# Mixture-of-experts results gated and added onto the residual rows in DRAM by accumulating scatters, with a plain norm as the finish

### What is the reference?

```python
def rmsnorm(x, g):
    return x * lax.rsqrt(jnp.mean(x * x, axis=-1, keepdims=True) + EPS) * g

def reference(x, ...):
    x = x + hybrid_mixer(rmsnorm(x, norm_mix_g), ...)          # called x2 in the kernel
    h = rmsnorm(x, norm_ffn_g)                                 # h2_rows
    # per token t: the two chosen experts e1, e2 with gates g1, g2
    # y_e = (silu(h @ w1[e]) * (h @ w3[e])) @ w2[e]
    x = x + g1 * y_e1 + g2 * y_e2
    return rmsnorm(x, final_g)                                 # float32 throughout
```

### What does the change do?

`project_out` also stores each tile of x2 to a DRAM tensor `sum_rows`. `route` also works out a gate for every slot: the gates are split into three bf16 parts and placed by 48 more small matmuls. ScalarE multiplies each expert's result by the slot's gate as it copies it out of PSUM. GpSimd's scatter adds onto the token's row of `sum_rows` instead of writing a row of `y_rows`, and each scatter waits for the one before it. `finish` loads `sum_rows` in eight tiles, all issued at once, and norms them in place; its loops are unrolled, and ScalarE takes the mean and the root in one instruction.

```diff
 def store_h2(t, s):                                        # project_out
+    sp.wait_ge(added, RING + t + 1)
+    sp.dma_start(sum_tiles[ds(t, 1)].rearrange("a p d -> p (a d)"), row(x2, t)).then_inc(summed, DMA)
     sp.wait_ge(h2_done, t + 1)
...
 # route, ScalarE and TensorE
+            act.wait_ge(gates_ready, 1)
+            act.activation(slot_gate[:, :], ps[:, 4, 0:BLOCKS], ACT.Copy)
...
+            pe.wait_ge(parts_ready, 1)
+            for part in range(GATE_PARTS):
+                for j in range(TOPK * TT):
+                    last = pe.matmul(ps[:, 4, 0:BLOCKS], at_slot[:, j, :], in_block_gate[:, part, j, :],
+                                     start=part == 0 and j == 0, stop=part == GATE_PARTS - 1 and j == TOPK * TT - 1)
+            last.then_inc(gates_ready, 1)
...
 # route, VectorE, behind in_block_tile and ahead of passed
+            flat_gates = gates[:, :, :].rearrange("p k t -> p (k t)")
+            then(dve.tensor_copy(gate_parts[:, 0, :], flat_gates))
+            then(dve.tensor_tensor(gate_rest[:, 0, :], flat_gates, gate_parts[:, 0, :], ALU.subtract))
+            then(dve.tensor_copy(gate_parts[:, 1, :], gate_rest[:, 0, :]))
+            then(dve.tensor_tensor(gate_rest[:, 1, :], gate_rest[:, 0, :], gate_parts[:, 1, :], ALU.subtract))
+            then(dve.tensor_copy(gate_parts[:, 2, :], gate_rest[:, 1, :]))
+            for part in range(GATE_PARTS):
+                ins = dve.tensor_tensor(in_block_gate[:, part, :, :], in_block[:, :, :],
+                                        bc(gate_parts[:, part, :], [P, TOPK * TT, BLOCKS], 2), ALU.mult)
+            ins.then_inc(parts_ready, 1)
...
 def scatter(n):                                            # experts
     s = n % RING
     pool.wait_ge(y_ready, n + 1)
-    pool.indirect_dma_start(out=y_rows, out_offset=bass.IndirectOffsetOnAxis(ap=scatter_dst[:, n:n + 1], axis=0),
-                            in_=y_out[:, s, :], in_offset=None, bounds_check=TOPK * SEQ - 1, oob_is_err=False).then_inc(scattered[s], DMA)
+    if n > 0:
+        pool.wait_ge(scattered[1 - s], DMA * ((n + 1) // RING))
+    pool.indirect_dma_start(out=sum_rows, out_offset=bass.IndirectOffsetOnAxis(ap=gather_src[:, n:n + 1], axis=0),
+                            in_=y_out[:, s, :], in_offset=None, bounds_check=SEQ - 1, oob_is_err=False,
+                            compute_op=ALU.add).then_inc(scattered[s], DMA)
...
-    act.activation(y_out[:, n % RING, :], banks(ps, 5, 2), ACT.Copy).then_inc(y_ready, 1)
+    act.activation(y_out[:, n % RING, :], banks(ps, 5, 2), ACT.Copy, scale=slot_gate[:, n:n + 1]).then_inc(y_ready, 1)
...
 # finish, after the change
+        total = sb("total", [P, TT, D])
+        @block.sync
+        def _(sp):
+            for t in range(TT):
+                load(sp, t)                                # total[:, t, :] <- sum_tiles[t]
+            for t in range(TT):
+                sp.wait_ge(scaled, t + 1)
+                sp.dma_start(out_tiles[t], total[:, t, :]).then_inc(stored, DMA)
...
+        @block.scalar
+        def _(act):
+            act.dma_start(gain_row[:, :], gain.rearrange("(a d) -> a d", a=1).to_broadcast([P, D])).then_inc(gain_loaded, DMA)
+            act.wait_ge(eps_set, 1)
+            act.activation(root[:, 0:1], eps[:, :], ACT.Sqrt).then_inc(warmed, 1)
+            for t in range(TT):
+                act.wait_ge(loaded[t], DMA)
+                act.activation(squares[:, :], total[:, t, :], ACT.Square, accum_out=sum_sq[:, t:t + 1]).then_inc(squared, 1)
+                act.wait_ge(squared, t + 1)
...
+                act.activation(root[:, t:t + 1], sum_sq[:, t:t + 1], ACT.Sqrt, bias=eps[:, :], scale=1.0 / D).then_inc(root_done, 1)
...
+            for t in range(TT):
+                dve.wait_ge(root_done, t + 1)
+                dve.reciprocal(rstd[:, t:t + 1], root[:, t:t + 1]).then_inc(rstd_done, 1)
+                dve.wait_ge(rstd_done, t + 1)
+                dve.scalar_tensor_tensor(out=total[:, t, :], in0=total[:, t, :], scalar=rstd[:, t:t + 1], in1=gain_row[:, :],
+                                         op0=ALU.mult, op1=ALU.mult).then_inc(scaled, 1)
```

More of the change, by code:

```diff
@@ L75 @@
 UNUSED = 1 << 16
+GATE_PARTS = 3
 Constants = namedtuple("Constants", "ident ident_bf ones tri tri_after tri_before causal_bf")
@@ L1618, in _, with project_out @@
                     dve.tensor_tensor(out, gate[:, s, 0, :], gate[:, s, 1, :], ALU.add).then_inc(added, 1)
-def project_out(nc, c, ps, w_out, x, merged, x2, gain, w_group, b_group, w_expert, b_expert, h2_rows, logits):
+def project_out(nc, c, ps, w_out, x, merged, x2, gain, w_group, b_group, w_expert, b_expert, h2_rows, sum_rows, logits):
     W_RING = 3
@@ L1671, in project_out @@
         h2_tiles = h2_rows.rearrange("(t p) d -> t p d", p=P)
+        sum_tiles = sum_rows.rearrange("(t p) d -> t p d", p=P)
+        summed = sem("x2_stored")
         block = ctx.enter_context(nc.Block())
@@ L1725, in _ @@
                 sp.wait_ge(stored[s], DMA * (TT // RING) + DMA)
+            sp.wait_ge(summed, DMA * TT)
         @block.scalar
@@ L1838, in _, with route @@
             logit(TT - 1, 1)
-def route(nc, c, ps, logits, gates, gather_src, scatter_dst, over_expert, weights):
+def route(nc, c, ps, logits, gates, slot_gate, gather_src, over_expert, weights):
     with ExitStack() as ctx:
@@ L1864, in route @@
         in_block_tile = sb("in_block_tile", [P, TOPK * TT, BLOCKS], BF16)
+        gate_parts = sb("gate_parts", [P, GATE_PARTS, TOPK * TT], BF16)
+        gate_rest = sb("gate_rest", [P, GATE_PARTS, TOPK * TT])
+        in_block_gate = sb("in_block_gate", [P, GATE_PARTS, TOPK * TT, BLOCKS], BF16)
+        source_i = sb("source_i", [P, BLOCKS], I32)
         row_of = sb("row_of", [P, BLOCKS])
@@ L1913, in route @@
         table_ready = sem("table_ready")
+        parts_ready = sem("gate_parts_ready")
+        gates_ready = sem("slot_gates_ready")
         block = ctx.enter_context(nc.Block())
@@ L2062, in _ @@
                                           op0=ALU.add, op1=ALU.add))
-            then(dve.tensor_copy(scatter_dst[:, :], source_f[:, :]))
-            dve.tensor_scalar(gather_src[:, :], scatter_dst[:, :], UNUSED + SEQ - 1, None, ALU.bitwise_and)
+            then(dve.tensor_copy(source_i[:, :], source_f[:, :]))
+            dve.tensor_scalar(gather_src[:, :], source_i[:, :], UNUSED + SEQ - 1, None, ALU.bitwise_and)
 UP_WAVES = 4
@@ L2117, in load_first_waves, with experts @@
         weights.load(sp, q)
-def experts(nc, c, ps, weights, h2_rows, y_rows, gather_src, scatter_dst):
+def experts(nc, c, ps, weights, h2_rows, sum_rows, slot_gate, gather_src):
     UP = range(UP_WAVES)
@@ L2371, in _, with overflow @@
                     down(n - 1)
-def overflow(nc, c, ps, w1, w3, w2, h2_rows, y_rows, gather_src, scatter_dst, over_expert):
+def overflow(nc, c, ps, w1, w3, w2, h2_rows, sum_rows, slot_gate, gather_src, over_expert):
     with ExitStack() as ctx:
@@ L2386, in overflow @@
         w2_sb = sb("over_w2", [P, FT, D])
-        index = sb("over_index", [P, 2], I32)
+        index = sb("over_index", [P, 1], I32)
         x_rows = sb("over_x", [P, D])
@@ L2436, in body @@
             def body(b):
-                pool.tensor_copy(index[:, 0:1], gather_src[:, ds(NE + b, 1)])
-                pool.tensor_copy(index[:, 1:2], scatter_dst[:, ds(NE + b, 1)]).then_inc(indexed, 1)
+                pool.tensor_copy(index[:, 0:1], gather_src[:, ds(NE + b, 1)]).then_inc(indexed, 1)
                 pool.wait_ge(indexed, b + 1)
@@ L2446, in body @@
                 pool.sem_inc(held, 1)
-                pool.indirect_dma_start(out=y_rows, out_offset=bass.IndirectOffsetOnAxis(ap=index[:, 1:2], axis=0),
-                                        in_=y_out[:, :], in_offset=None, bounds_check=TOPK * SEQ - 1, oob_is_err=False).then_inc(scattered, DMA)
+                pool.indirect_dma_start(out=sum_rows, out_offset=bass.IndirectOffsetOnAxis(ap=index[:, 0:1], axis=0),
+                                        in_=y_out[:, :], in_offset=None, bounds_check=SEQ - 1, oob_is_err=False,
+                                        compute_op=ALU.add).then_inc(scattered, DMA)
                 pool.wait_ge(scattered, DMA * b + DMA)
@@ L2472, in body @@
                 dve.wait_ge(down_done, 1 + b + 1)
-                dve.tensor_copy(y_out[:, :], banks(ps, 5, 2)).then_inc(y_ready, 1)
+                dve.tensor_scalar(y_out[:, :], banks(ps, 5, 2), slot_gate[:, ds(NE + b, 1)], None, ALU.mult).then_inc(y_ready, 1)
             each(dve, body)
@@ L2505, in _, with finish @@
             each(pe, body)
-def finish(nc, x2, gates, y_rows, gain, out):
-    DEPTH = 4
+def finish(nc, sum_rows, gain, out):
     with ExitStack() as ctx:
@@ L2519, in finish @@
         gain_row = sb("final_row", [P, D])
-        y_tile = sb("y_tile", [P, DEPTH, TOPK, D])
-        total = sb("total", [P, DEPTH, D])
-        squares = sb("final_squares", [P, D])
+        total = sb("total", [P, TT, D])
```

(44 more changed lines are left out.)

### What does the profiler show before the change?

How to read it: one execution, slowest core, us unless ns; L and a number is a source line. 1 busy time by engine, 2 the same in 40 slices (tenths; PEclk the granted TensorE clock), 3 DMA queues, 4 the chain that set the end, 5 groups by cost and what they waited for, 6 DMA issues and landing times. The chain is left out here.

```text
span 1930.4 us, 20194 instructions
## 1 busy us (share of the span) xinstructions
PE 1662.2 (86%) x7766; PEld 1332.3 (69%) x7766; DVE 1105.6 (57%) x1038; ACT 865.9 (45%) x927; POOL 410.0 (21%) x235
## 2 busy tenths in 40 slices
PE   6999996988879999576799879649999999999950
PEld 5788885767767787354478768538888888878840
DVE  5210002655555465588663243378998888888836
ACT  5111123545544322222142132147887777777833
POOL 2122123222230421355343100011111111111100
PEclk8999997999999999788799999769999999999985
DMA  4122222000101120010133142369999999999935
GB/s 144 44 77 92 95 96 47 23 23 22 39 28 50 49 55 11 22 33 22 49 101 107 60 167 87 114 234 359 383 386 380 378 374 380 370 374 380 366 126 221
DMA packets 197672, 307.29 MB, mean 159 GB/s; under 512 B 28480, under 2 KB 98112, under 8 KB 197584
## 3 DMA queue, kind: packets, MB, share of 16 engines
q1 hardware_dynamic: 184336, 274.61, 41.0%
q0 software_dynamic: 9216, 16.80, 2.3%
q10 hardware_dynamic: 4032, 14.68, 1.9%
HBM read 285.03 MB, written 37.78 MB: 167 GB/s over the span
## 5 line engine op out<-in xcount | busy, mean ns | idle before, releaser
L2265 DVE TENSOR_TENSOR weights_lo<-weights_raw,weights_hi 128x2048 fp32r<-128x2048 f32 x192 | 436.4, 2291 | 69.8 <-ACT weights_hi L2206 66.8
L2206 ACT ACTIVATE weights_hi<-weights_raw 128x2048 fp32r<-128x2048 f32 x192 | 365.9, 1919 | 130.3 <-DMA weights_raw<-in_w 75.8
L249 PE MATMUL ps<-h_hi,w_hi 128*128 128x512 f32 x768 | 312.3, 407 | 11.3 <-DVE v_split L883 10.1
L249 PE MATMUL ps<-h_lo,w_hi 128*128 128x512 f32 x768 | 307.5, 400 | 0.0
L249 PE MATMUL ps<-h_hi,w_lo 128*128 128x512 f32 x768 | 307.3, 400 | 0.0
L409 POOL TENSOR_TENSOR w_lo<-w_raw,w_hi 128x1024 fp32r<-128x1024 f32 x48 | 116.8, 2434 | 461.4 <-ACT w_hi L405 461.4
L249 PEld LDWEIGHTS ps<-h_hi,w_hi 128*128 128x128 f32 x768 | 147.0, 191 | 43.8 <-DVE v_split L883 10.5
L249 PEld LDWEIGHTS ps<-h_hi,w_lo 128*128 128x128 f32 x768 | 146.5, 191 | 36.0
L249 PEld LDWEIGHTS ps<-h_lo,w_hi 128*128 128x128 f32 x768 | 146.8, 191 | 31.9
L2334 PE MATMUL ps<-weights_hi,x_hi 128*128 128x512 f32 x512 | 162.0, 398 | 0.0
L2334 PE MATMUL ps<-weights_lo,x_hi 128*128 128x512 f32 x512 | 159.1, 392 | 0.0
(11 more groups left out here) (312 smaller groups left out, 2866.8 us busy)
## 6 DMA issues: line engine op xcount, KB each, us to landing
weights_raw<-in_w SPq DMA_DIRECT2D x384, 512.0 KB, 7.0
w_raw<-in_w_in SPq DMA_DIRECT2D x48, 512.0 KB, 3.8
gate<-gate_rows SPq DMA_DIRECT2D x16, 512.0 KB, 4.3
y_tile<-y_rows SPq DMA_DIRECT2D x8, 1024.0 KB, 7.3
gate_rows<-stage ACTq DMA_DIRECT2D x10, 512.0 KB, 2.6
x_all<-in_x SPq DMA_DIRECT2D x8, 512.0 KB, 7.2
silu_z<-stage ACTq DMA_DIRECT2D x8, 512.0 KB, 2.6
z_chunk<-silu_z SPq DMA_DIRECT2D x8, 512.0 KB, 3.9
```

The costliest lines, as they stand in the source:

```text
L249: ins = pe.matmul(out[n], a, b[n], start=opens, stop=closes)
L2206: act.activation(weights.hi[:, s, :, :], weights.raw[:, r, :, :], ACT.Copy).then_inc(w_hi_done[s], 1)
L2265: dve.tensor_tensor(weights.lo[:, s, :, :], weights.raw[:, r, :, :], weights.hi[:, s, :, :].bitcast(F32), ALU.subtract).then_inc(w_lo_done ...
```

### How long did it take before?

| what | value |
|---|---|
| median of 3 runs | 1934.27 us (1930.38 to 1934.71) |
| the profiled execution's own time | 1932.26 us |
| its span in the profile | 1930.4 us |
| granted clock over the span | 0.93 |
| TensorE matmul, VectorE, ScalarE, GpSimd busy | 86%, 57%, 45%, 21% |
| moved by DMA | 307.29 MB, mean 159 GB/s |
| routing starts, first expert work starts | 1241.1, 1268.5 us |
| last result of an expert in SBUF, finish starts | 1861.0, 1873.9 us |

### What was predicted before the run?

The prediction took DMA to bound the expert stage. Finish -32, routing +4, accumulating scatters +14 and last landing +2 summed to -12 us, giving 1922 us, between 1903 and 1952, with 0.58 for faster by over 0.3%.

### What happened to the run time?

The kernel needs nearly the same time, 0.44% more.

| what | before | after |
|---|---|---|
| median | 1933.75 us (9 runs, 1926.61 to 1935.44) | 1942.30 us (9 runs, 1934.37 to 1943.69) |
| span of the profiled execution | 1930.4 us | 1940.5 us |
| routing, to the first expert work | 1241.08 to 1268.45: 27.4 us | 1241.68 to 1272.74: 31.1 us |
| first to last copy of an expert's result | 1318.0 to 1860.9: 542.9 us | 1322.7 to 1899.0: 576.3 us |
| last copy to the finish's first load | 13.3 us | 16.4 us |

The ratio is 1.0044, 95% interval 1.0028 to 1.0060: slower, by 8.5 us by the medians. The stages of the two spans differ by +3.7 us in routing, +33.4 us among the experts, +3.1 us for the last scatter and -31.1 us in the finish; 1 us more lies ahead of routing and between it and the first copy. The sum is the 10.1 us between the spans.

A forecast was written before the change was run, and what follows sets the result against it.

The forecast's parts named there:

- The finish would fall by 32 us: Finish, about 56 us before: one half-size load per tile and no gate sums bring it to some 24 us.
- Its three parts: Finish: first tile there after about 4 us, eight tiles 14 us, scaling and storing the last about 5 us.
- Routing would grow by 4 us: Routing: three longer and five short VectorE passes ahead of the first gather's indices add 4 us; gate matmuls run beside.
- The store of x2 would cost nothing: Storing x2, ahead of routing: the DMA engines are idle there, so it adds no time.
- The last scatter would land 2 us later: Between experts and finish: the last scatter's longer landing stands bare ahead of the finish and adds 2 us.
- The expert stage is bound by DMA: Expert stage: ScalarE waits 67.9 us of 400 for weights, and the queues take all of 16 engines' time.
- The size of that read: Expert stage: the accumulating scatter's destination read adds 21 us at full price, less if overlapping the write; 14 us taken.
- the strong case to the other side: Expert stage: read and add hold engines per row, 64 us in place of 14, kernel 1972 us; slower overall had 0.24.

### Why was the prediction wrong?

The change costs 8.5 us because the accumulating scatters take DMA engine time from the weight stream, 33.4 us over the expert stage (from the first to the last copy of an expert's result out of PSUM), and the shorter finish gives back only 31.1 us. With the add alone left out the kernel took 1904.88 us in place of 1942.30, and the expert stage 542.9 us in place of 576.3, exactly the stage of the kernel before.

The steps of the prediction, in its order:

- The finish would fall by 32 us, to some 24 us. It fell by 31.1 us, from 56.2 to 25.1 us: right as a sum. Its three parts were less near and in part made up for each other: 4 us were given to the first tile, 14 us to eight tiles and 5 us to the last scaling and store, and the trace has 5.2 us to the first square, 11.4 us to the end of the last one and 8.6 us from there.
- Routing would grow by 4 us for eight more VectorE operations ahead of the gather's indices, with the gate matmuls hidden beside them. It grew by 3.7 us, and the gate matmuls ended before VectorE had the gather's indices: right.
- The store of x2 would cost nothing. The part ahead of routing differs by 0.6 us between the two traces: nothing to be seen.
- The last scatter would land 2 us later. The stretch from the last copy to the finish's first load grew by 3.1 us: near.
- The expert stage is bound by DMA, so that an accumulate's read shows in the time. Right, and shown from both sides: with a sixth of each expert's weights left unloaded, adding and overwriting scatters gave the same stage, 536.0 us, and with full loads they stood 33.4 us apart.
- The size of that read. This is the step that failed. The prediction gave the full price of one direction of the row traffic as 21 us, from half of the 7.3% that gathers and scatters held of the engines over 590 us, and then took 14 us, on the guess that part of the read would overlap the write. No such discount shows in the time, and 21 us was too low itself. A kernel with each plain scatter done twice took 576.0 us for the stage against 543.7 us with one: 32.3 us for a pass over the rows. The add took 30.2 us in kernels that, like these two, issue each gather one expert earlier, and 33.4 us in the order of the change. So an accumulate costs about what a second plain pass over its rows costs, and that is 1.0 us of the stage per expert, where 14 us come to 0.44 and 21 us to 0.66.

With 33 us in place of 14 the prediction's own sum is -32 + 4 + 33 + 2 = +7 us, close to the 8.5 us measured. The range, 1903 to 1952 us, held the time, but the side was wrong; the strong case to the other side, a trip to memory per row that costs the weights 64 us, 2 us per scatter, did not come about at that size.

Why is a pass dearer than its packets' share? In the kernel before, the stage stood at two limits at once. TensorE alone needs 17.7 us per expert, the spacing of the copies in both kernels that load a sixth less weights. The first experts of every kernel run at that pace, and the later ones at the weight stream's: about 18.2 us per expert before, 19.4 us with the add and 19.4 us with plain scatters done twice. The step from 18.2 to 19.4 is 1.2 us. From 1330 to 1830 us the share of the gathers' and scatters' queue rose from 7.4% to 11.1% of the engines, which at 19.4 us per expert is about 0.8 us more per expert (2.15 against 1.35 us). The queues from 1330 to 1830 us, before and then after:

```profile
q1 hardware_dynamic: 76485, 174.34, 94.4%
q0 software_dynamic: 7780, 14.00, 7.4%
```

```profile
q1 hardware_dynamic: 71406, 163.20, 89.2%
q0 software_dynamic: 7660, 14.20, 11.1%
```

Of the other 0.4 us about 0.1 us went with the weights' own packets, as a megabyte of weights held the engines 1% longer, and about 0.3 us with the sum of both queues' shares, which fell from 101.8% to 100.3%. Traffic as a whole had become a little slower, and plain passes do the same: over this stretch the kernel with each plain scatter done twice moved 370 GB/s, and the one with single plain scatters 377. The share of one queue shows only its own packets' time and not what the packets beside it lose. What in the memory or the engines makes that loss was not tried, nor was the time of the engines told apart from that of the memory behind them: the lighter loads relieve both.

TensorE's waits pointed at another cause. In the changed kernel it waited 28.9 us out of 400 for gathered rows, against 3.5 us before, and the gather is issued right behind the scatter that had become slower. With every gather issued about one expert earlier, that wait disappeared from this stretch, the stage took 573.9 us in place of 576.3, and the kernel stood at ratio 1.0045 to the kernel before, where the change itself stands at 1.0044. The wait had been the place at which a shortage of DMA showed, and it moved.

The Trainium skill, "DMA: Bandwidth & Descriptors", section "Rules for kernel authors", says that an accumulating DMA reads its destination and writes it later, so an earlier DMA's semaphore must be waited for. No run here left that wait out. The traces agree with the read: from 1400 to 1600 us the queue with the adding scatters holds the engines for 12.2% with 6.04 MB listed, as much as 9.50 MB do in the kernel with plain scatters done twice. The same page, section "Issuing engines are not separate DMA queues", has all issuing engines' transfers run on the same 16 DMA engines. By that rule scatters issued by GpSimd take from weights issued by SyncE; the trace agrees, with 5.2 points of share lost by the weights' queue, from 94.4% to 89.2%.

### What carries over to other kernels?

Before moving an addition into the scatters of a stage, look at the DMA share that the stage has without the addition. Here it was 1.02, and the accumulates cost what a second pass over their rows costs (33 us for 8 MB); with lighter loads it was 0.93, rose to 0.95 to 0.97 with the addition, and the stage grew by nothing. Between 0.93 and 1.02 nothing was tried. By these numbers such a change pays where the stage has spare DMA, or where the stage at the end gives back more than the pass costs; here the plainer finish gave 31 us. No run here has the whole change pay. When a new wait appears behind a DMA, move that DMA earlier before believing that it is the cause: in this stage, short of DMA, the wait moved to other instructions and the time stayed.

### What did the runs show of the hardware?

- One pass of 8 MB of 4 KB rows from SBUF to scattered rows in DRAM, beside a weight stream that fills the engines, cost 32.3 us of stage, which is 8.4 MB in 32.3 us or 260 GB/s, while all traffic of that kernel together moved at 370 GB/s.
- The page of the profile counts an accumulating scatter's bytes once: 16.81 MB for the GpSimd queue with the add and 16.80 MB without it, and 280.84 MB read from memory in both kernels. The read shows only in the share of engine time, 3.5% against 2.3% of the span.
- GpSimd took 1.95 us to issue an accumulating scatter and 1.38 us for a plain one with the same indices, and it cost nothing here, since GpSimd was busy for 78 of the 500 us from 1330 to 1830 us.
- After one table load for the root in the finish (1.28 us, while the first tile was on its way), squares and roots alternated eight times with no further load.
